# Two fused transformer blocks: retention stages in one block, second weight tiles split early on GpSimd, and three moved waits

## The edit

Six edits.
1. In every stage behind a norm, the second weight tile is split before the norm's own work: ScalarE copies `w_hi` at the end of the block before (`two_ahead`, now in all stages), and GpSimd, not VectorE, computes `w_lo` at the start of the new block. VectorE and ScalarE skip that tile in the first trip.
2. Retention's keys, queries, values and gates become one block of programs; the values use other PSUM banks, and the gates wait for the rotations.
3. In the heads of retention, the total of the third head runs behind the first product of the fourth, and the total of the fourth runs beside the output projection, whose first two tiles take rows 0 to 11 in turn before rows 12 to 15.
4. In the delta layer the gather of the first queries' squares moves from product 15 of tile 6 to product 7 of tile 7.
5. In the opening ScalarE first takes a root of a constant, ahead of its DMAs, and the two roots become one.
6. The first kernel weights' second tile is copied to `w_hi` in the opening.

```diff
-    def split_lo(self, dve, w, i, j):
+    def split_lo(self, eng, w, i, j, on=None):
...
+        (on or self.nc.vector).tensor_tensor(self.w_lo[:, s, 0:w.size], self.raw[:, s, 0:w.size],
...
+    def gpsimd(self, pool):                                   # Up; alike in the other stages
+        self.K.split_lo(pool, self.up, 0, 1, on=self.K.nc.gpsimd)
...
             if two_ahead:
-                K.split_hi(act, *K.after(w, w.trips - 1, w.unroll - 1, 2, True))
+                K.split_hi(act, *K.second_of_next(w))
...
-            if two_ahead:
-                K.split_lo(dve, *K.after(w, w.trips - 1, w.unroll - 1, 2, True))
...
+            def first_pair(i, last):
+                for k0, k1 in ((0, before.LATE), (before.LATE, w.rows)):
+                    for j in range(2):
+                        pe.wait_ge(K.lo_ready, K.tile_no(w, i, j) + 1)
+                        hi, lo = K.weights(w, j, K.w_hi), K.weights(w, j, K.w_lo)
+                        for k in range(k0, k1):
+                            if j == 0:
+                                before.row_ready(pe, k)
+                            at = slice(cols[0] - base, cols[0] - base + wd)
+                            mm = split_products(nc, K.ps[:, j, 0:wd], hi[:, k, 0:P], lo[:, k, 0:P], src[0][:, k, at],
+                                                src[1][:, k, at], k == 0, k == w.rows - 1)
+                        if k1 == w.rows:
+                            mm.then_inc(K.tile_used, 1)
...
+            with K.nc.Block() as block:
+                @block.tensor
+                def _(pe):
+                    for stage in (keys, queries, values, gates):
+                        stage.tensor(pe)
...
+    LATE = NV * (RET_HEADS - 1)
+
     def row_ready(self, pe, row):
-        if row % self.NV == 0:
+        if row == self.LATE // 2:
+            self.total(pe, RET_HEADS - 1)
+        if row >= self.LATE:
+            pe.wait_ge(self.S["lo"], row + 1)
+        elif row % self.NV == 0:
             pe.wait_ge(self.S["lo"], row + self.NV)
...
-            if h:
-                total(h - 1)
+            if 0 < h < RET_HEADS - 1:
+                self.total(pe, h - 1)
             for m in range(NV):
                 e = h * NV + m
                 bank = 5 + e % 2
+                if m == 1 and h == RET_HEADS - 1:
+                    self.total(pe, h - 1)
...
-        total(RET_HEADS - 1)
...
-            if 2 <= t <= 9 and n == 15:
+            if 2 <= t <= 9 and n == 15 and t != 6:
                 gather(t - 1)
+            if (t, n) == (7, 7):
+                gather(5)
...
             def _(act):
+                act.wait_ge(S["made"], 1)
+                nc.scalar.activation(K.std[:, 0:1], K.eps[:], ACT.Sqrt)
                 act.dma_start(meta[:], I["meta_tokens"]).then_inc(S["meta"], 16)
                 load_all(K, act, pairs[:by_act], S["rows"])
-                act.wait_ge(S["made"], 1)
```

More of the change, by code:

```diff
@@ L448, in vector @@
         rest(*pieces[-1])
[L451 to L469, removed]
-                    K.split_ahead(K.split_hi, act, w, i, j, last)
[L471 to L484, removed]
-                    K.split_ahead(K.split_lo, dve, w, i, j, last)
[L486 to L519, removed]
@@ new lines, with __init__, sync, scalar @@
+class Project:
+    def __init__(self, K, w, dest, cols, base=0, func=ACT.Copy, norm=None):
+        self.K, self.w, self.dest, self.cols, self.base, self.func, self.norm = K, w, dest, cols, base, func, norm
+        self.M, self.wd = w.cols // P, width(cols)
+        self.freed = K.outs_freed
+        K.outs_freed += w.tiles
+    def sync(self, sp):
+        self.K.over_tiles(sp, self.w, lambda i, last: self.K.loads(sp, self.w, i, last))
+    def gpsimd(self, pool):
+        if self.norm:
+            self.K.split_lo(pool, self.w, 0, 1, on=self.K.nc.gpsimd)
+    def scalar(self, act):
+        K, nc, w, M, cols = self.K, self.K.nc, self.w, self.M, self.cols
+        if self.norm:
+            self.norm.scalar(act)
+        def first(i, last):
+            trip(i, last, self.norm is not None)
+        def trip(i, last, early=False):
+            for j in range(w.unroll):
+                if j or not early:
+                    K.split_ahead(K.split_hi, act, w, i, j, last)
+                act.wait_ge(K.tile_used, K.tile_no(w, i, j) + 1)
+                for m in range(M):
+                    ins = nc.scalar.activation(K.chunk(self.dest, (w.unroll * i + j) * M + m, cols, self.base),
+                                               K.out_psum((j % 2) * M + m, cols), self.func)
+                ins.then_inc(K.psum_free, 1)
+        K.over_tiles_peeled(act, w, first, trip)
+    def vector(self, dve):
+        K, w = self.K, self.w
+        if self.norm:
+            self.norm.vector(dve)
+        def first(i, last):
+            trip(i, last, self.norm is not None)
+        def trip(i, last, early=False):
+            for j in range(w.unroll):
+                if j and early:
+                    dve.wait_ge(K.lo_ready, K.tile_no(w, 0, 1) + 1)
+                if j or not early:
+                    K.split_ahead(K.split_lo, dve, w, i, j, last)
+        K.over_tiles_peeled(dve, w, first, trip)
+    def tensor(self, pe):
+        K, nc, w, M, cols, wd = self.K, self.K.nc, self.w, self.M, self.cols, self.wd
+        def first(i, last):
+            trip(i, last, self.norm and self.norm.first_products)
+        def trip(i, last, first_products=None):
+            for j in range(w.unroll):
+                pe.wait_ge(K.lo_ready, K.tile_no(w, i, j) + 1)
+                pe.wait_ge(K.psum_free, i * w.unroll + (self.freed + j - 1))
+                hi, lo = K.weights(w, j, K.w_hi), K.weights(w, j, K.w_lo)
+                def product(m, s, k):
+                    at = slice(cols[0] + s * wd, cols[0] + (s + 1) * wd)
+                    return split_products(
+                        nc, K.ps[:, ((j % 2) * M + m) * cols[1] + s, 0:wd],
+                        hi[:, k, m * P:(m + 1) * P], lo[:, k, m * P:(m + 1) * P],
+                        K.h_hi[:, k, at], K.h_lo[:, k, at], k == 0, k == w.rows - 1)
+                outs = [(m, s) for m in range(M) for s in range(cols[1])]
+                if first_products and j == 0:
+                    mm = first_products(pe, [(K.ps[:, m * cols[1] + s, 0:wd], wd, cols[0] + s * wd,
+                                              lambda k, m=m: hi[:, k, m * P:(m + 1) * P],
+                                              lambda k, m=m: lo[:, k, m * P:(m + 1) * P]) for m, s in outs])[-1]
+                else:
+                    for m, s in outs:
+                        for k in range(w.rows):
+                            mm = product(m, s, k)
+                mm.then_inc(K.tile_used, 1)
+        K.over_tiles_peeled(pe, w, first, trip)
@@ L588, in _ @@
                 K.over_tiles_unrolled(w, lambda i, last: side.loads(sp, w, i, last))
-        if before and not isinstance(before, Up):
+        if before:
             @block.gpsimd
@@ L598, in _, with first, trip @@
                 before.scalar(act)
-            def trip(i, last):
+            def first(i, last):
+                trip(i, last, isinstance(before, RetentionHeads))
+            def trip(i, last, early=False):
                 for j in range(w.unroll):
-                    K.split_ahead(K.split_hi, act, w, i, j, last)
+                    if j or not early:
+                        K.split_ahead(K.split_hi, act, w, i, j, last)
                     if j % parts < parts - 1 or not stats:
@@ L607, in trip @@
                         stats.square(act, per * M * i + (g * M + m), g * M + m)
-            K.over_tiles(act, w, trip)
+            K.over_tiles_peeled(act, w, first, trip)
             if stats:
@@ L642, in _ @@
             if side is None:
-                K.over_tiles(dve, w, trip)
+                K.over_tiles_peeled(dve, w, first, trip)
             else:
@@ L688, in trip @@
                     mm.then_inc(K.tile_used, 1)
-            if side is None:
+            def first_pair(i, last):
+                for k0, k1 in ((0, before.LATE), (before.LATE, w.rows)):
+                    for j in range(2):
+                        pe.wait_ge(K.lo_ready, K.tile_no(w, i, j) + 1)
+                        hi, lo = K.weights(w, j, K.w_hi), K.weights(w, j, K.w_lo)
+                        for k in range(k0, k1):
[5 more added lines that the diff above has]
+                        if k1 == w.rows:
+                            mm.then_inc(K.tile_used, 1)
+            if isinstance(before, RetentionHeads):
+                K.over_tiles_peeled(pe, w, first_pair, trip)
+            elif side is None:
                 K.over_tiles_peeled(pe, w, first, trip)
@@ L730, in scalar, with first, trip @@
         self.norm.scalar(act)
-        def trip(i, last):
+        def first(i, last):
+            trip(i, last, True)
+        def trip(i, last, early=False):
             for j in range(up.unroll):
                 o = i * up.unroll + j
```

(201 more changed lines are left out.)

48 lines of the change are left out of this document (25 added, 23 removed).

## The program it belongs to

```python
def _mixer_retention(h, cos, sin, w_in, w_out):
    q, k, v, g = jnp.split(h @ w_in, SPLIT_RET, axis=-1)
    q, k = _rotary(q, cos, sin), _rotary(k, cos, sin) * (RET_QK_DIM ** -0.5)
    ...                                   # o: decayed causal scores times v, 4 heads of 512
    o = _rms_noaffine(o).reshape(B, T, 2 * D_MODEL)      # per head: o * rsqrt(mean(o*o) + eps)
    return (jax.nn.silu(g) * o) @ w_out

def gated_deltanet_mixer(h, w_in, conv_w, ...):
    qkv, z, a, b = jnp.split(h @ w_in, ...)
    q, k, v = jnp.split(jax.nn.silu(causal_depthwise_conv(qkv, conv_w)), ...)
    q, k = l2_norm(q), l2_norm(k)         # per head: needs the sum of squares
    ...

x = x + g1 * mixer(norm(x));  x = x + g2 * swiglu(norm(x), w_in, w_out)      # each layer
```

## Baseline

| | |
|---|---|
| time, median of 3 | 3074.26 us |
| the profiled execution | 3069.41 us, span 3067.6 us |
| mean granted TensorE clock | 0.979 of full speed |
| TensorE (PE) busy | 2941.2 us, 96% |
| VectorE (DVE) busy | 1441.6 us, 47% |
| ScalarE (ACT) busy | 1107.0 us, 36% |
| GpSimd (POOL) busy | 85.8 us, 3% |
| `w_hi` copies, ScalarE, x237 | 1756 ns each on average |
| `w_lo` subtractions, VectorE, x237 | 2104 ns each on average |
| HBM read, mean rate | 286.16 MB, 95 GB/s |

### Its profile

How to read it: one execution, slowest core, us unless ns; L and a number is a source line. 1 busy time by engine, 2 the same in 40 slices (tenths; PEclk the granted TensorE clock), 3 DMA queues, 4 the chain that set the end, 5 groups by cost and what they waited for, 6 DMA issues and landing times. The chain is left out here.

```text
span 3067.6 us, 39418 instructions
## 1 busy us (share of the span) xinstructions
PE 2941.2 (96%) x16406; PEld 2491.5 (81%) x16406; DVE 1441.6 (47%) x1613; ACT 1107.0 (36%) x1519; POOL 85.8 (3%) x92
## 2 busy tenths in 40 slices
PE   8999999999999899999998988999999999899999
PEld 8889999998976678888776787788887787778887
DVE  5664323334314544445475745544546755543322
ACT  5443332232232224331354534434223336443321
POOL 0000000003200000000000000000002000000000
PEclk9999999999999999999999999999999999899999
DMA  4112332223221235556421221455555221033322
GB/s 132 63 42 79 86 96 81 85 83 104 69 90 48 55 89 164 153 144 192 120 82 56 69 42 42 120 155 156 167 170 118 83 83 32 15 96 96 91 85 84
DMA packets 409377, 292.68 MB, mean 95 GB/s; under 512 B 24851, under 2 KB 388180, under 8 KB 409250
## 3 DMA queue, kind: packets, MB, share of 16 engines
q1 hardware_dynamic: 403210, 286.68, 32.0%
q0 software_dynamic: 1600, 3.55, 0.7%
q10 hardware_dynamic: 4440, 0.64, 0.2%
HBM read 286.16 MB, written 4.13 MB: 95 GB/s over the span
## 5 line engine op out<-in xcount | busy, mean ns | idle before, releaser
L197 DVE TENSOR_TENSOR w_lo<-w_raw,w_hi 128x2048 fp32r<-128x2048 f32 (+3 forms) x237 | 498.6, 2104 | 523.4 <-ACT w_hi L191 522.9
L191 ACT ACTIVATE w_hi<-w_raw 128x2048 fp32r<-128x2048 f32 (+3 forms) x237 | 416.2, 1756 | 261.7 <-PE ps L278 150.3
L276 PE MATMUL ps<-ffn_h_hi,w_hi 128*128 128x264 f32 (+1 forms) x1008 | 324.5, 322 | 3.1 <-DVE w_lo L197 3.1
L278 PE MATMUL ps<-ffn_h_hi,w_lo 128*128 128x264 f32 (+1 forms) x1008 | 323.8, 321 | 0.0
L277 PE MATMUL ps<-ffn_h_lo,w_hi 128*128 128x264 f32 (+1 forms) x1008 | 323.7, 321 | 0.0
L276 PE MATMUL ps<-up_act_hi,w_hi 128*128 128x512 f32 (+1 forms) x880 | 310.1, 352 | 0.1
L277 PE MATMUL ps<-up_act_lo,w_hi 128*128 128x512 f32 (+1 forms) x880 | 309.3, 351 | 0.0
L278 PE MATMUL ps<-up_act_hi,w_lo 128*128 128x512 f32 (+1 forms) x880 | 309.2, 351 | 0.0
L276 PE MATMUL ps<-up_h_hi,w_hi 128*128 128x512 f32 x672 | 265.8, 396 | 3.6 <-DVE w_lo L197 3.6
L278 PE MATMUL ps<-up_h_hi,w_lo 128*128 128x512 f32 x672 | 266.1, 396 | 0.0
L277 PE MATMUL ps<-up_h_lo,w_hi 128*128 128x512 f32 x672 | 265.8, 396 | 0.0
(11 more groups left out here) (581 smaller groups left out, 5623.1 us busy)
## 6 DMA issues: line engine op xcount, KB each, us to landing
mod_raw<-in_w_ada_dram SPq DMA_DIRECT2D x128, 384.0 KB, 3.7
w_raw<-in_ffn_w_gu_dram SPq DMA_DIRECT2D x88, 512.0 KB, 5.1
w_raw<-in_w_ffn_in_dram SPq DMA_DIRECT2D x88, 512.0 KB, 5.1
w_raw<-in_ret_w_in_dram SPq DMA_DIRECT2D x24, 1024.0 KB, 5.1
w_raw<-in_ffn_w_down_dram SPq DMA_DIRECT2D x32, 704.0 KB, 4.5
w_raw<-in_w_ffn_out_dram SPq DMA_DIRECT2D x32, 704.0 KB, 4.6
w_raw<-in_dsw_w_in_dram SPq DMA_DIRECT2D x18, 1024.0 KB, 4.9
w_raw<-in_gdn_w_in_dram SPq DMA_DIRECT2D x16, 1024.0 KB, 5.5
```

What stands on the lines that cost most here:

```text
L191: self.nc.scalar.activation(self.w_hi[:, s, 0:w.size], self.raw[:, s, 0:w.size], ACT.Copy).then_inc(self.hi_ready, 1)
L197: self.nc.vector.tensor_tensor(self.w_lo[:, s, 0:w.size], self.raw[:, s, 0:w.size], self.w_hi[:, s, 0:w.size].bitcast(F32), ALU.subtract). ...
L276: nc.tensor.matmul(out, w_hi, h_hi, start=first, stop=False)
L278: return nc.tensor.matmul(out, w_lo, h_hi, start=False, stop=last)
```

## On the chip

The kernel needs nearly the same time, 0.23% more.

The changed kernel takes 3076.09 us (median of 20 runs, 3071.86 to 3081.19) against 3068.88 us before (20 runs, 3064.03 to 3074.32). The ratio is 1.0023, with a 95% interval of 1.0017 to 1.0029: slower by about 7 us, where 3057 had been forecast. The forecast took 17 us from the 3074.26 of three runs, which lay 5.4 above the median of the 20. The profiled execution has a span of 3074.6 us against 3067.6.

What follows compares the result with a forecast made beforehand. TensorE, busy 96% of the span, left roughly 126 us of idle time to win. Gains of 27 us less 3 (new wait), 3 (contention), 2 (copies) and 2 (later waits) left 17: 3057 us, 3042 to 3070 in 8 of 10.

Steps and rivals of the forecast that it cites:

- Three microseconds in all for contention: Eight norms: GpSimd's second-tile subtraction beside VectorE's scaling was put at a cost of 3 us in all.
- the waits for that tile: Stages behind a norm: of 8.0 us of waits for a second tile's low half, 7 would be won.
- the strongest way to the other side: Eight norms: GpSimd's seven microseconds slow VectorE's and each norm's start by 3 us or more, ending near 3078 us.
- The gather of the first queries' squares waits 5.0 us, of which 4.5 are won: Delta layer: this gather's 5.0 us wait would be covered by half a tile of other products, winning 4.5.
- ScalarE's copy before each border costs 2: Block borders: ScalarE's early copy of the second tile before each would add 2 us in all.
- the one border that VectorE's own subtraction had held: Behind the one stage already splitting two ahead: VectorE's 2.1 us subtraction leaves the tail, winning 1.5 us.
- the last head's sum of squares: Retention's last total: 4.51 us idle and the slow products behind it, together a gain of about 6.5 us.
- the block borders inside retention: Three borders inside retention, two waits given as 3.4 and 2.3 us: all but half a microsecond goes, winning 5.
- the third head's sum: Retention's heads: the total of the third head would gain perhaps 1.5 us.
- a new wait of 3 for the third tile of the output projection: Retention's output: paired first tiles end almost together, before the third tile's split is ready, adding about 3 us.
- The opening, 1 forecast: Start of the kernel: the changed opening would gain perhaps 1 us.

## Afterwards

### Why the prediction was wrong

The main cause of the slowdown is one GpSimd instruction per norm. The change moved the subtraction for the second weight tile from VectorE, behind the norm, to GpSimd, at the norm's start. While GpSimd's instruction runs, 4.5 us, VectorE's first subtraction of the norm stands: in retention's norm it took 3.81 us instead of 0.43, ended 0.3 us behind GpSimd's instruction, and TensorE waited 3.62 us for it. The other seven norms were much alike (waits of 2.8 to 4.0 us), and in each the granted clock was at half (1.2 GHz) behind the wait. The eight norms became 28.3 us longer, and the rest of the kernel 21.3 shorter. With VectorE doing that subtraction again, and all other edits kept, the kernel took 3041.8 us, against 3076.1 for the change and 3068.9 before.

- *"Three microseconds in all for contention": this step failed.* I counted GpSimd's part as early enough for the second tile, which it was (the waits for that tile, 7.7 us, went as forecast), and put 3 us in all on what it does to VectorE's scaling. The scaling, which reads PSUM, ran at its usual pace; the subtraction behind it was held. The stretch from the norm's first scaling to the second tile's products grew by 28.3 us over the eight norms, where I had forecast a net gain from that edit. I had named the case in one sentence as the strongest way to the other side, 3 us or more per norm, ending near 3078; that is nearly what happened, 3.5 per norm, and I held it unlikely though the trace of before could have priced it.
- *The kernel before already showed it.* In its retention, GpSimd rotates the keys while VectorE rotates the queries. VectorE's timeline there:

```profile
757.39 10.31 DVE L1935 TENSOR_TENSOR ret_q_t<-ret_q_t,ret_gate 128x1024 f32<-128x1024 f32 x3
...
786.84 3.73 DVE L1935 TENSOR_TENSOR ret_q_t<-ret_q_t,ret_gate 128x1024 f32<-128x1024 f32 x3
```

  and GpSimd's, whose last instruction ends at 784.77:

```profile
770.13 14.64 POOL L1942 TENSOR_TENSOR ret_k_t<-ret_k_t,ret_gate 128x1056 f32<-128x1056 f32 x4
```

  The same VectorE instruction took 3.44 us beside GpSimd (10.31 / 3) and 1.24 alone (3.73 / 3). In the first mixer it is plainer still: first GpSimd, then VectorE:

```profile
136.82 4.65 POOL L1275 TENSOR_TENSOR ab_x<-ab_conv,ab_gate 128x2112 f32<-128x2112 f32 x1 [10.94 <-DVE ab_conv L1664]
```

```profile
137.89 0.72 DVE L1732 TENSOR_REDUCE ab_stats<-ab_meta_s 128x32 f32<-128x544 f32 x1
138.65 0.27 DVE L1733 TENSOR_REDUCE ab_mm_stats<-ab_mm_s 16x8 f32<-16x128 f32 x1
138.96 2.54 DVE L1734 TENSOR_TENSOR ab_mm_stats<-ab_mm_stats,ab_sinks 16x8 f32<-16x8 f32 x1
```

  An instruction of 16x8 elements took 2.54 us and ended at 141.50, with GpSimd's at 141.47; the reductions ahead of it, which read one tensor, were not held. VectorE's rows beside the GpSimd rotation, from which I took GpSimd's pace, would have priced the change right. That pace was also bent by the sharing: 3.6 us for 1056 columns gave me 7 for a whole tile, which took 4.53.
- *"The gather of the first queries' squares waits 5.0 us, of which 4.5 are won": wrong.* The wait belonged to the next gather, of the second queries' squares; the moved one had waited for nothing. The wait is 5.0 us before and after. The line of the view of waits is shared by eight gathers; the times of the single instructions would have told them apart.
- *"ScalarE's copy before each border costs 2": not so.* From the root to the first scaling no norm became longer, and the one border that VectorE's own subtraction had held became 2.0 us shorter, as forecast (1.5).
- *Retention, right in the sum.* I put 6.5 on the last head's sum of squares, 5 on the block borders inside retention and 1.5 on the third head's sum, against a new wait of 3 for the third tile of the output projection: 10 in all. The stage outside its norm became about 11 us shorter; the wait for the last sum went from 4.51 to 1.08, the wait for the third from 5.33 to 2.75, and the new wait is 3.00.
- *The opening, 1 forecast, 2.0 measured.* ScalarE's one table load now runs before the first data arrive, where two stood before and between the squares, and one root serves where two did.

Outside the norms the kernel became 21.3 us faster, 4.2 of them by the granted clock in the dilated layer and not by any edit that the runs show; the forecast failed because the one part that it priced at 3 us cost more than all the others won.

### What to carry to other kernels

Before handing an elementwise instruction with SBUF inputs to GpSimd, look at what VectorE does in those microseconds, not at whether GpSimd will be done in time: if VectorE is on the path there and reads two tensors from SBUF, even a tiny instruction of it can stand until GpSimd's ends. Either keep the work on VectorE behind its critical part (3041.8 us here) or cut GpSimd's instruction into short ones (3043.1 us in four pieces); waiting until VectorE is through avoids the hold but is late (3061.6 us). And when one line of the view of waits covers many instructions, find the one that waited before moving any of them.

### What the runs showed of the hardware

- A VectorE instruction with both inputs in SBUF was held until the GpSimd subtraction that had started before it ended (3.81 us for 0.43 us of work); one with a PSUM input ran freely (two scalings in 0.89 us), and a GpSimd memset of 1.81 us held nothing. Both forms of VectorE's subtraction, with two and with three operands, were held alike (3.81 to 3.89 and 3.67 to 3.74 us). The Trainium skill, page "SBUF — State Buffer", section "Who interferes with whom", says this as a rule: a VectorE instruction with two SBUF inputs contends with a GpSimd instruction that reads SBUF, and not with one that only writes it. The same page of the Trainium skill, section "SBUF: two separate sides", adds that the one that starts first holds the shared ports for its whole instruction. The traces agree on each point, with the numbers above.
- GpSimd took 4.53 us for the 128x2048 subtraction that took VectorE 2.28. The Trainium skill, page "GPSIMD Engine Reference", in its opening lines, calls VectorE roughly twice as fast in ordinary elementwise work; the trace agrees.
- With GpSimd's subtraction cut into four instructions, the two engines took turns: VectorE's came through between two pieces, 0.55 to 1.12 us each, and GpSimd's total grew only from 4.53 to 5.86 us. That kernel came within 1.3 us of the one in which VectorE does the subtraction (3043.1 and 3041.8 us), which I had not expected.
- A wait of 3.62 us was followed by a granted TensorE clock of 0.50 (1.2 GHz) for at least 3.5 us. When VectorE took the subtraction again, the eight stretches from a norm's first scaling to its second tile became 37.0 us shorter. TensorE's waits for normed low halves fell by 23.4 of these (27.6 to 4.2), and waits for second tiles of 2.3 came back. The same products kept TensorE busy for 101.0 us in place of 117.3, with a granted clock of 0.84 to 1.00 in the single stretches in place of 0.71 to 0.91: the slow clock was most of the other 16 us.
